# Expert rows of a two-layer mixture-of-experts backbone: gathered by lists of token numbers instead of sorted in memory

## What was changed

Token rows are written to HBM once, in token order, by plain DMAs from ACT's queue. For each expert a list of token numbers (`idx`) is made: DVE compares each pair's rank among its expert's tokens with the row numbers 0 to 127 (`pick`, 0 or 1), and PE multiplies these by the token numbers put at the chosen expert (`choices`). Two more such lists give the addresses to which results are written, at 2 x token + choice. POOL loads an expert's rows by an indirect DMA through `idx`; places of an expert that no token fills hold token number 0. The results are read back by plain DMAs from SP's queue. Small records of 32 bytes, 128 for each indirect DMA, are written by `slot` for the extra passes. ACT's table loads are written by hand. The last norm's factor is taken for each token, with tokens on partitions, and applied after the transposes. The constants grow by 204 columns, of which 64 are copied to `rec` by DVE at the start.

```diff
-        adaR = [zrow[:, 0:512], R[:, :], UB[:, 2 * D:2 * D + 512]]
+        adaR = [zrow[:, 0:512], R[:, :], V[:, 3 * D + FE:4 * D]]
+        picks = [zrow[:, :], UB[:, 3 * D:4 * D], UB[:, 2 * D:3 * D]]
...
@@ sync @@
+            def load_results(l):
+                m = moes[l]
+                sp.wait_ge(m.end, l + 1)
+                for s in m.y_out:
+                    sp.wait_ge(s, 16 * len(m.y_c) * (E // 2))
+                by_token = Ys[0:2 * TL[l] * P, :].rearrange("(t p k) d -> t k p d", p=P, k=2)
+                for t in range(TL[l]):
+                    for k, to in enumerate((Wt, Ht)):
+                        sp.dma_start(to[:, t, :], by_token[t, k]).then_inc(m.y_in[t // 2], 16)
...
                 if n == 2:
-                    for s in moes[0].y_in:
-                        sp.wait_ge(s, 64)
+                    load_results(0)
...
@@ gpsimd @@
-                pool.wait_ge(m.slot_r, 1)
-                for t in range(T):
-                    pool.wait_ge(m.rows_c, 2 * (t + 1))
-                    for k in range(2):
-                        pool.indirect_dma_start(
-                            Hs[:, :], bass.IndirectOffsetOnAxis(ap=slot[:, k * NT + t:k * NT + t + 1].bitcast(U32), axis=0),
-                            Vrows[:, t, :], None).then_inc(m.scat, 16)
...
-                    pool.dma_start(hrow[0:M, e % 2, :], Hs[bass.ds(r, M), :]).then_inc(m.h_in[e % 2], 16)
+                    pool.indirect_dma_start(
+                        hrow[0:M, e % 2, :], None, Hs[:, :],
+                        bass.IndirectOffsetOnAxis(ap=idx[0:M, e:e + 1].bitcast(U32), axis=0)).then_inc(m.h_in[e % 2], 16)
+                pool.wait_ge(m.idx_r, l + 1)
+                pool.wait_ge(m.hs_w, 16 * sum(TL[0:l + 1]))
                 for e in range(2):
                     load_rows(e)
+                pool.wait_ge(m.slot_r, l + 1)
+                for k in range(2):
+                    for t in range(T):
+                        pool.indirect_dma_start(
+                            Ls[:, :], bass.IndirectOffsetOnAxis(ap=slot[:, k * T + t:k * T + t + 1].bitcast(U32), axis=0),
+                            rec[:, k, t, :], None).then_inc(m.rec_w, 16)
...
@@ tensor @@
-                pe.matmul(ps[:, 2, 2 * T * E:3 * T * E], before, pair[:, 0, 0:T, :], start=True, stop=True)
+                pe.matmul(ps[:, 2, 2 * T * E:3 * T * E], before, pair[:, 0, 0:T, :], start=True, stop=False)
+                for d in range(1, T):
+                    pe.matmul(ps[:, 2, (2 * T + d) * E:3 * T * E], ones, pair[:, 0, 0:T - d, :],
+                              start=False, stop=(d == T - 1))
...
+                for i in range(1 + NH):
+                    pe.wait_ge(m.pick_r, i + 1)
+                    for n in range(2 * T):
+                        mm = pe.matmul(list_out(i), pick(l, i)[:, n, :], choices(l, min(i, 1))[:, n, :],
+                                       start=(n == 0), stop=(n == 2 * T - 1))
+                    mm.then_inc(m.list_p, 1)
...
-            norm("fin", Vt, CTX, 2)
+                for t in range(2):
+                    for k in range(KC):
+                        chunk_done(pe, n_sq, "fin", k)
+                        mm = pe.matmul(ps[:, 2, t:t + 1], Vt[:, k, CTX + t * P:CTX + (t + 1) * P], C(C_MEAN, 1),
+                                       start=(k == 0), stop=(k == KC - 1))
...
@@ scalar @@
+                table(SIGMOID)
+                act.wait_ge(m.route_p, l + 1)
...
+                for t in range(T):
+                    act.wait_ge(m.rows_c, 2 * (t + 1))
+                    act.dma_start(Hs[t * P:(t + 1) * P, :], Vrows[:, t, :]).then_inc(m.hs_w, 16)
+                table(SILU)
                 if l == 0:
+                    act.wait_ge(m.hs_w, 16 * sum(TL[0:l + 1]))
                     ada_rows_copy(2)
...
@@ vector @@
+                for i, (r0, n) in enumerate(((0, P), (0, MH), (MH, MQ))[0:1 + NH]):
+                    v.tensor_tensor(pick(l, i).rearrange("p s (c r) -> p s c r", r=n),
...
+                                    ALU.is_equal).then_inc(m.pick_r, 1)
...
+                v.wait_ge(m.list_p, 1)
+                v.tensor_copy(idx[:, :], list_out(0)).then_inc(m.idx_r, 1)
...
+            v.wait_ge(cst_in, 16)
+            v.tensor_copy(rec[:, :, :, :].rearrange("p k t w -> p (k t w)"), C(C_REC, 2 * NT * REC)).then_inc(eps_r, 1)
             v.wait_ge(vec_t, 1)
             v.tensor_copy(colA[:, :], ps[:, 0, 0:P]).then_inc(vec_c, 1)
...
+            for k in range(KC):
+                v.tensor_scalar(H[:, k, CTX:NTOK], X[:, k, CTX:NTOK], colB[:, B_FIN + k:B_FIN + k + 1], None,
+                                ALU.mult).then_inc(fin_g, 1)
             v.wait_ge(n_inv, FACTORS["fin"])
-            for k in range(KC):
-                v.scalar_tensor_tensor(H[:, k, CTX:NTOK], X[:, k, CTX:NTOK], colB[:, B_FIN + k:B_FIN + k + 1],
-                                       R[:, CTX:NTOK], ALU.mult, ALU.mult).then_inc(n_h, 1)
+            for t in range(2):
+                v.wait_ge(fin_t, 2 * t + 2)
+                v.tensor_scalar(Wt[:, t, 512:D], ps[:, 5 + 2 * t, :], fin_r[:, t:t + 1], None,
+                                ALU.mult).then_inc(fin_d, 1)
```

More of the change, by code:

```diff
@@ L168, in constants @@
         c[r::QW, C_SEL + r] = 1.0
+    c[:, C_IOTA:C_IOTA + P] = i[None, :]
+    for t in range(NT):
+        c[:, C_TOK + t] = t * P + i
+        for k in range(2):
+            to = 2 * (t * P + i) + k
+            c[:, C_DST + k * NT + t] = to
+            at = C_REC + (k * NT + t) * REC
+            c[:, at] = t * P + i
+            for part in range(2):
+                c[:, at + 1 + part] = 2 * to + part
+            for part in range(4):
+                c[:, at + 3 + part] = 4 * to + part
     for h in range(2):
@@ L311, in chunk_done @@
             eng.wait_ge(s, NORM[name] * KC + k + 1)
+        once = {k: sem(f"moe_{k}") for k in ("end", "route_p", "route_c", "route_t", "score_r", "pair_r", "rank_p", "slot_r", "over_r", "num_r", "idx_r", "wrow_r", "hs_w", "rec_w")}
         class Moe:
@@ L603, in experts @@
                     pool.nop()
-                pool.wait_ge(m.end, 1)
-                for t in range(T):
-                    for k, dst in enumerate((Wt, Ht)):
-                        pool.indirect_dma_start(
-                            dst[:, t, :], None, Ys[0:2 * NTOK, :],
-                            bass.IndirectOffsetOnAxis(ap=slot[:, k * NT + t:k * NT + t + 1].bitcast(U32), axis=0)
-                        ).then_inc(m.y_in[t // 2], 16)
+                pool.wait_ge(m.end, l + 1)
             for l in range(DEPTH):
@@ L1035, in take_factor @@
             def take_factor(name, bank, c0):
+                table(LN)
                 if name == "ln":
@@ L1241, in _ @@
             squares(CTX, lambda k: (moes[1].mix_x, k + 1))
-            take_factor("fin", 2, CTX)
-            for g in range(4):
-                act.wait_ge(fin_t, g + 1)
-                act.copy(Wt[:, g // 2, (g % 2) * 512:(g % 2 + 1) * 512], ps[:, 4 + g, :]).then_inc(fin_c, 1)
+            act.wait_ge(n_ms, NORM["fin"] + 1)
+            act.activation(fin_r, ps[:, 2, 0:2], ACT.Ln, bias=epsc[:, 0:1]).then_inc(n_log, 1)
+            act.wait_ge(n_log, FACTORS["fin"])
+            act.activation(fin_r, fin_r, ACT.Exp, scale=-0.5).then_inc(n_inv, 1)
+            act.wait_ge(n_inv, FACTORS["fin"])
+            for t in range(2):
+                act.wait_ge(fin_t, 2 * t + 1)
+                act.mul(Wt[:, t, 0:512], ps[:, 4 + 2 * t, :], fin_r[:, t:t + 1]).then_inc(fin_c, 1)
         @block.vector
@@ new lines, in experts, with cols @@
+                link(v.tensor_tensor(mine, off.unsqueeze(1).unsqueeze(1).to_broadcast([P, 2, T, E]), both, ALU.mult))
+                link(v.tensor_reduce(t1[:, 8:10, 0:T], mine, AX.X, ALU.add))
+                v.tensor_tensor(slot[:, 0:2 * T].rearrange("p (k t) -> p k t", k=2), t1[:, 8:10, 0:T],
+                                rank.rearrange("p (k t) -> p k t", k=2), ALU.add).then_inc(m.slot_r, 1)
+                def cols(ap, n):
+                    return ap.rearrange("p (k t) -> p k t", k=n)[:, :, 0:M]
@@ L1380, in experts, with rows_copy, rows @@
+                def rows_copy(b, h):
+                    return v.tensor_copy(cols(hT[:, b, h * 512:(h + 1) * 512], 4), cols(ps[:, 5 + h, :], 4))
+                def rows(e):
+                    for h in range(2):
+                        v.wait_ge(m.h_t, 2 * e + h + 1)
+                        c = rows_copy(e % 2, h)
+                    c.then_inc(m.h_c, 1)
+                if l == 0:
+                    take_mods(2)
+                rows(0)
                 for k in range(2):
```

220 lines of the change are left out of this document (124 added, 96 removed).

## The program it belongs to

```python
def _moe(h, router_w, router_b, w_gate, w_up, w_down):
    scores = jax.nn.sigmoid((h @ router_w).astype(jnp.float32))
    sel = scores + router_b.astype(jnp.float32)
    ...                                        # the best of 4 groups of 4 experts
    _, idx = lax.top_k(jnp.where(in_group, sel, -jnp.inf), TOP_K)      # 2 of 16
    wts = jnp.take_along_axis(scores, idx, axis=-1)
    wts = wts / jnp.sum(wts, axis=-1, keepdims=True)
    ...
    for e in range(N_EXPERTS):
        a = jax.nn.silu(h @ w_gate[e]) * (h @ w_up[e])
        out = out + gates[:, e:e + 1] * (a @ w_down[e])
    return out
...
    return _rms_norm(lat, final_norm_g)
```

## The kernel as it stood

| | us |
|---|---|
| median of 3 runs | 1253.29 |
| lowest and highest | 1249.24, 1255.57 |
| the profiled execution's own time | 1252.89 |
| its span, first to last instruction | 1251.4 |
| PE busy | 1009.3 (81%) |
| DVE, ACT, POOL busy | 378.1, 272.1, 168.7 |
| chain of work that ended last | PE 49%, DMA 24%, no wait shown ("issue") 9%, POOL 8% |

### Profiler output for the unedited kernel

One profiled execution on the slowest core, in us unless ns is written; L12 is line 12 of the kernel. 1 busy time (PEld: TensorE's weight loads), 2 busy tenths in 40 slices (PEclk: granted clock), 3 DMA queues, 4 the chain that ended last, 5 costly groups with the idle time before them and its releaser, 6 DMA issues.

```text
span 1251.4 us, 11979 instructions
## 1 busy us (share of the span) xinstructions
PE 1009.3 (81%) x4512; PEld 475.7 (38%) x4512; DVE 378.1 (30%) x841; ACT 272.1 (22%) x490; POOL 168.7 (13%) x175
## 2 busy tenths in 40 slices
PE   5799989998279996888818999996874977788763
PEld 3244435443134443333305546444652333333323
DVE  2089896203311111111124104337124111111102
ACT  3304563417000000000015002124340000000003
POOL 2007880000201111101030000000001111110010
PEclk9799989999689999989958999999896989998886
DMA  9975546619849999999756113100243999999932
GB/s 323 390 270 198 205 168 228 226 67 393 341 154 395 389 388 380 398 394 404 282 184 232 68 68 135 68 32 36 72 179 119 377 400 399 395 401 405 410 137 97
DMA packets 64853, 319.33 MB, mean 255 GB/s; under 512 B 4234, under 2 KB 4579, under 8 KB 52498
## 3 DMA queue, kind: packets, MB, share of 16 engines
q1 hardware_dynamic: 54176, 284.17, 59.0%
q0 software_dynamic: 9968, 33.11, 7.5%
q10 hardware_dynamic: 642, 1.13, 0.3%
HBM read 301.22 MB, written 17.17 MB: 254 GB/s over the span
## 4 chain that ended last, share of the span: by engine, by line
PE 49%; DMA 24%; issue 9%; POOL 8%; ACT 4%; DVE 4%; SPq 2%; POOLq 0%; PEldq 0%; DVEq 0%; ACTq 0%
DMA ring<-in_moe_w_up 14%; PE ps L711 14%; PE ps L926 6%; POOL V L522 6%; PE ps L922 4%; PE ps L899 4%; DMA H<-in_moe_w_up 4%; PE ps L620 3%; PE ps L727 3%; PE ps L983 2%; DVE ps L1577 2%; DMA token_rows<-V,slot 2%; PE ps L650 2%; DMA ring<-in_ada_w 2%; PE ps L963 2%
## 5 line engine op out<-in xcount | busy, mean ns | idle before, releaser
L711 PE MATMUL ps<-ring,UB 128*64 128x512 f32 (+1 forms) x1136 | 274.8, 560 | 54.7 <-DMA ring<-in_moe_w_up 33.9
L711 PEld LDWEIGHTS ps<-ring,UB 128*64 128x64 f32 (+1 forms) x1136 | 92.5, 136 | 179.9 <-issue 171.0
L1459 DVE COPY V<-ps 128x384 f32<-128x384 f32 (+1 forms) x32 | 15.7, 491 | 397.9 <-PE ps L620 397.9
L1577 DVE SCALAR_TENSOR_TENSOR ps<-UB,cw,ps 128x512 f32<-128x512 f32 (+1 forms) x174 | 117.0, 710 | 3.3
L862 PE MATMUL ps<-H,ring 128*128 128x512 f32 x256 | 115.0, 608 | 1.8 <-ACT H L1051 1.8
L1078 ACT ACTIVATE V<-ps 64x512 f32<-64x512 f32 (+1 forms) x46 | 24.1, 525 | 389.4 <-PE ps L711 389.3
L727 PE MATMUL ps<-ring,V 128*64 128x512 f32 (+1 forms) x544 | 97.1, 535 | 2.5 <-issue 2.0
L926 PE MATMUL ps<-H,ring 128*128 128x256 f32 (+1 forms) x256 | 89.0, 502 | 6.1 <-ACT H L1051 5.1
L522 POOL TENSOR_TENSOR V<-V,zrow 128x512 f32<-128x512 f32 x60 | 76.5, 1274 | 101.1 <-ACT zrow L1139 92.6
L620 PE MATMUL ps<-cst,UB 128*128 128x128 f32 x320 | 46.7, 288 | 47.5 <-DMA UB<-token_rows 41.9
L711 PE MATMUL ps<-W,UB 128*64 128x512 f32 (+1 forms) x160 | 69.1, 613 | 13.8 <-DMA ring<-in_moe_w_up 12.7
(11 more groups left out here) (227 smaller groups left out, 1063.4 us busy)
## 6 DMA issues: line engine op xcount, KB each, us to landing
ring<-in_moe_w_up SPq DMA_DIRECT2D x25, 2048.0 KB, 24.5
ring<-in_moe_w_down SPq DMA_DIRECT2D x24, 2048.0 KB, 29.8
ring<-in_moe_w_gate SPq DMA_DIRECT2D x24, 2048.0 KB, 28.2
ring<-in_ada_w SPq DMA_DIRECT2D x20, 2048.0 KB, 15.8
ring<-in_conv_pw_w SPq DMA_DIRECT2D x6, 2048.0 KB, 19.1
ring<-in_diff_w_qkv SPq DMA_DIRECT2D x6, 2048.0 KB, 13.0
W<-in_moe_w_gate SPq DMA_DIRECT2D x5, 2048.0 KB, 30.4
W<-in_ada_w SPq DMA_DIRECT2D x4, 2048.0 KB, 7.9
```

What stands on the lines that cost most here:

```text
L711: mm = pe.matmul(dst, hT[:, b, k * P:(k + 1) * P][:, half_rows(h)], w[:, k, c * n:(c + 1) * n], start=(k == 0), stop=(k == KC - 1))
L1577: i = v.scalar_tensor_tensor(dst, src, w, o, ALU.mult, ALU.add)
```

## A guess before measuring

The prediction took the weight stream to bound the mixtures, started late by each head. Head 0 20, head 1 9, tails 4, norm 5, less 0.3 at the start, sum to 38: 1215 us, range 1203 to 1232.

## Timing with the edit

Run time went down by 2.9%.

The changed kernel takes 1216.48 us, the median of 4 runs from 1215.14 to 1217.53; the kernel before took 1253.05 in the same comparison (4 runs, 1249.24 to 1255.57). The ratio is 0.971, with a 95% interval from 0.968 to 0.974: 3% faster. The profiled execution took 1217.53 with a span of 1215.9, so it is 35.4 us shorter than the profiled execution of before (1252.89). The forecast was 1215, 38 us shorter.

What follows compares the result with a forecast made beforehand.

Steps and rivals of the forecast that it cites:

- the stream's hole: Weight stream stops ahead of each mixture's plateau; a head ending x us earlier starts the plateau x us earlier.
- Head 0: Head of mixture 0: sorting goes, expert 0's rows turned at 329.7 instead of 349.62; gain 20 us, from 11 to 23.
- three lists of 8 matmuls at 0.24: Head of mixture 0, PE making the token and address lists: 5.8 us, ending at 321.1.
- the three count matmuls: Head of mixture 0, three small matmuls added to the ranks: 0.24 us each, 0.7 together.
- the modulation's pieces: Head of mixture 0, PE's 24 matmuls behind the lists: 6.3 us, the middle of 7.18 and 5.36.
- Head 1: Head of mixture 1: rows turned at 947.8 instead of 956.85; gain 9 us, from 6 to 10.
- Tails: Reading results back after each mixture by plain loads, 13.2 and 7.9 us; gain about 2 and 2, bounds 0 and 3 each.
- Norm: Last norm with one-column matmuls and the factor after the transposes; gain 5 us, from 3 to 7.
- the 0.3 lost that was forecast: Start of the kernel: the constants' stream grows by 0.1 MB, costing 0.3 us.
- The stream cannot follow: Rival: records at upper bound, PE at lower clock, ACT's writes late; head 0 gives 11, time 1231; chance 0.15.
- The head does not matter: Rival: stream bound by bytes from its start, only tails and norm remain, 9 us, time 1244; chance 0.07.
- One row read over and over: Rival: empty expert places repeatedly read token 0's row, making the kernel slower, 1268 at six times the normal; chance 0.05.

Runs made afterwards that it cites:

- lists twice: Each of mixture 0's 24 list matmuls done twice, against the changed kernel: 1227.02 us, ratio 0.980.
- the last run: Changed kernel plus modulation's pieces before counts, three filler matmuls, SP's three pieces held until two gathers land, next pieces held behind tail loads: 1210.59 us, ratio 0.966.

## Looking back

### Why the prediction was right, and where it was not

**The bound.** That the stream's hole is what a head costs, was right: a loss of 10.2 us in the head came back as 7.9 at the end of mixture 0 and as 12.6 in the time (lists twice), and a head 14 us sooner left the end of mixture 0 13.9 sooner. That 14.0 and 13.9 agree so closely is in part chance, as the last run above shows.

**Head 0: 13 instead of 20.** The term that failed in size is "three lists of 8 matmuls at 0.24". The row of 0.96 us for four is from a place where PE was busy and the granted clock full. Here PE had idled 4.7 and 2.1 us ahead, the granted clock was 0.5, and a product took 0.43: 10.4 instead of 5.8, 4.6 us. By the same cause the three count matmuls took 1.4 instead of 0.7, and the modulation's pieces 8.05 instead of the 6.3 taken from the middle of two rows, 1.8 us. These make 7.1 of the 7 missing. The prediction did name the lower clock, but in a rival, though 7.18 in the earlier trace rows stood at this very place; its 11 for head 0 at the lower clock was near the 13 measured. The other steps came out: the rows were there ahead of PE (gather at 322.45), and its own work bound it.

**Head 1: 6.8 instead of 9.** The same term: a product of the lists took 0.47, not 0.24, and the list that `idx` needs 1.86 where some 1.0 was taken, with ranks and counts slower by the same cause. The gather's 3.9 us against 3.5 + 0.4 was exact.

**Tails: 4.1 and 2.7 instead of 2 and 2.** The loads themselves gave less than was forecast (14.7 us from 619.50 to 634.16 against 15.1, where 13.2 was forecast; 8.0 against 9.6, where 7.9 was). In mixture 0, 3.4 of the 4.1 come from elsewhere: the chain of before has 3.80 us of PE's sequencer at the branch behind the last expert,

```profile
632.95 3.80 PEldq L792
```

and the changed kernel has 0.42 at that branch, in its second profile too. No run tested what makes it long or short; that most of this gain was not forecast and has no known cause is luck for the sum.

**Norm: 4.6 of 5** (the prediction's own items gave 4.3), with the transposes at 3.65 as forecast (3.7) and the mean at 4.05 (3.8).

**What was not in the sum.** The stretch to the router, 1.3 us better than the 0.3 lost that was forecast: ACT's hand-written Ln load ahead of the convolution's layer norm left the chain, where it had 1.28, but the start of the router varies by more than that between executions; 3.2 us in attention, where work of PE fell at the higher clock, as the 8 products in the chain that took 3.78 before and take 2.01 now (in the second profile of the same kernel they take 3.79 again, and only 0.5 of the 3.2 is left, so this is the execution's chance and no effect of the change); 1.7 at the output DMAs, four of 256 KB instead of two of 512; against it 1.6 lost in mixture 1's plateau. Together 4.5 us (1.3 + 3.2 + 1.7 - 1.6 - 0.1), half of what the heads lacked. So 1217.5 beside 1215 is closer than its steps: the two heads were 9.2 us too high, the rest 6.9 too low (35.4 instead of 37.7). That these cancel is luck, as neither the 3.2 in attention nor the 3.4 at the branch was seen ahead.

**Rivals.** "The stream cannot follow" gave the right size for head 0 and for the clock in it, but not its mechanism, since the records cost nothing. "The head does not matter" is refuted by the doubled lists; in part it is true of a head earlier than the changed kernel's, as the last run shows. "One row read over and over" is refuted.

### What to carry to other kernels

Price small matmuls behind a wait at the clock that the row at the same place shows, not at that of the nearest busy stretch: the factor was nearly two here, on a chain in which the engines take turns. Where a short transfer on the critical path (row writes, a gather) shares the DMA engines with a weight stream, freeing stream slots earlier can make the kernel slower; hold the stream until the short transfer has landed, and look for the next short transfer behind it. A gain on the path holds one for one only down to the next bound, so ask what the stream does in the new time, byte by byte. And profile the same kernel twice before giving a gain of 3 us in one stretch a cause.

### What the hardware showed that was not expected

- A gather of 96 rows of 4 KB needed 4.2 us from issue to turned rows on half idle DMA engines (the last run; the 64 rows of mixture 1 took 3.9) and 11.5 with three 2 MB pieces issued at the same moment; the 2 MB of token-row writes landed at 322 with one piece issued beside them and at 333 with four.
- Nine filler matmuls moved the lists from 10.4 to 6.8 us by the granted clock, and the profiled end by only 2.7 of the 6.6 us won; the last norm's mean took 3.8 to 4.05 us in most profiles and 6.83 in three, with the same code.
- 2560 gathered rows that are all one row take no longer than 2560 of which 1024 are (1214.54 against 1214.46), and without 12 x 128 records of 32 bytes the time is the same (1214.13).
